# A bias table made at the beginning of the projection, and a second weight tile loaded across each stage boundary

**Trace summary.** The page is one execution under the profiler, slowest core; times in us unless marked ns, Lnnn a source line. Parts: engine busy times, 40 slices in busy tenths (PEclk is TensorE's granted clock), DMA queues, the critical chain, the costliest instruction groups (busy, mean ns, idle before and its releaser), DMA issues. The chain is left out here.

```text
span 3320.2 us, 48465 instructions
## 1 busy us (share of the span) xinstructions
PE 3139.8 (95%) x17905; PEld 2957.9 (89%) x17925; DVE 1303.1 (39%) x2453; ACT 916.7 (28%) x1898; POOL 1034.8 (31%) x773
## 2 busy tenths in 40 slices
PE   5999999999999999979999799987998999899997
PEld 4999999999999989979999788876878999888875
DVE  5000553746476639910000166444863212120411
ACT  5111222121323132111111355443653111131422
POOL 1222121112232322222222375535752222133453
PEclk7999999999999999989999899997999999999999
DMA  4222222222232332244222453346435333253442
GB/s 147 64 77 78 64 81 73 57 76 80 75 93 77 87 88 79 61 124 111 73 86 82 137 157 103 91 111 152 117 96 179 114 116 107 88 213 107 148 149 99
DMA packets 432083, 341.55 MB, mean 103 GB/s; under 512 B 37244, under 2 KB 391644, under 8 KB 428428
## 3 DMA queue, kind: packets, MB, share of 16 engines
q1 hardware_dynamic: 398992, 275.97, 29.7%
q10 hardware_dynamic: 32956, 63.77, 6.0%
HBM read 264.25 MB, written 75.48 MB: 102 GB/s over the span
## 5 line engine op out<-in xcount | busy, mean ns | idle before, releaser
L447 POOL TENSOR_TENSOR w_in_tile_lo<-w_in_tile_raw,w_in_tile_hi 128x512 fp32r<-128x512 f32 x316 | 410.8, 1301 | 1402.7 <-ACT w_in_tile_hi L467 1402.7
L574 PE MATMUL banks<-h_early_hi,w_in_tile_hi 128*128 128x384 f32 (+1 forms) x2528 | 648.8, 337 | 6.3 <-POOL w_in_tile_lo L447 3.8
L574 PE MATMUL banks<-h_early_hi,w_in_tile_lo 128*128 128x384 f32 (+1 forms) x2528 | 645.6, 336 | 0.0
L574 PE MATMUL banks<-h_early_lo,w_in_tile_hi 128*128 128x384 f32 (+1 forms) x2528 | 645.4, 336 | 0.0
L467 ACT CAST w_in_tile_hi<-w_in_tile_raw 128x512 fp32r<-128x512 f32 x316 | 196.1, 621 | 1269.4 <-PE banks L574 1153.3
L574 PEld LDWEIGHTS banks<-h_early_hi,w_in_tile_hi 128*128 128x128 f32 (+1 forms) x2528 | 439.7, 188 | 16.1 <-issue 7.7
L574 PEld LDWEIGHTS banks<-h_early_hi,w_in_tile_lo 128*128 128x128 f32 (+1 forms) x2528 | 440.0, 188 | 0.6
L574 PEld LDWEIGHTS banks<-h_early_lo,w_in_tile_hi 128*128 128x128 f32 (+1 forms) x2528 | 439.8, 188 | 0.5
L741 DVE MAX8 top<-score 128x8 f32<-128x384 f32 (+6 forms) x224 | 247.1, 1103 | 33.0 <-DVE score L744 1.1
L2299 POOL TENSOR_TENSOR w_out_tile_lo<-w_out_tile_raw,w_out_tile_hi 128x512 fp32r<-128x512 f32 x128 | 175.8, 1378 | 221.8 <-ACT w_out_tile_hi L2309 221.8
L744 DVE MATCH_REPLACE8 score<-top,score 128x384 f32<-128x384 f32 (+6 forms) x224 | 242.9, 1084 | 0.0
(11 more groups left out here) (238 smaller groups left out, 4925.3 us busy)
## 6 DMA issues: line engine op xcount, KB each, us to landing
w_in_tile_raw<-in_w_in SPq DMA_DIRECT2D x440, 256.0 KB, 2.9
w_out_tile_raw<-in_w_out SPq DMA_DIRECT2D x128, 256.0 KB, 3.0
product<-spill ACTq DMA_DIRECT2D x46, 544.0 KB, 3.3
u_b<-product SPq DMA_DIRECT2D x32, 544.0 KB, 6.3
product<-spill ACTq DMA_DIRECT2D x32, 384.0 KB, 2.5
merged<-u_b ACTq DMA_DIRECT2D x16, 544.0 KB, 7.4
x_rows<-in_x_prompt SPq DMA_DIRECT2D x8, 1024.0 KB, 5.3
b_q_raw<-product SPq DMA_DIRECT2D x32, 256.0 KB, 4.6
```

The lines of the kernel that those rows point to most:

```text
L447: pool.tensor_tensor(s.w_lo[:, q, :, :], s.w_raw[:, q, :, :], s.w_hi[:, q, :, :].bitcast(F32), ALU.subtract).then_inc(lo_made, 1)
L574: last = pe.matmul(ps[0:m, 3 * slot + c, 0:w], w_[:, q, kq, 0:m], tokens, start=(k == 0 and w_ is s.w_hi and h_ is s.h_hi), stop=(k == KT ...
```

**Old kernel.**

| | before |
|---|---|
| median of three runs | 3323.03 us |
| profiled execution | 3322.01 us, span 3320.2 us |
| granted TensorE clock, mean | 0.973 |
| TensorE busy | 3139.8 us (95%) |
| weight load busy | 2957.9 us (89%) |
| VectorE, ScalarE, GpSimd busy | 1303.1, 916.7, 1034.8 us |
| DMA | 341.55 MB, 103 GB/s over the span |

**Computes.**

```python
p = einsum('btd,dp->btp', rmsnorm(x), w_in)        # one projection: q, k, v, indexer, z, gates
qa,ka,va,qi,wi,ki,za,qb,kb,vb,zb,ga,gb = split(p)
score = einsum('bths,bth->bts', relu(qi . ki), wi) # indexer; each query keeps its top 256 keys
o_a = softmax(qa . k_selected + bias_a[t5_bucket(key_pos - query_pos)]) @ v_selected
o_b = softmax(qb . k_window  + bias_b[t5_bucket(key_pos - query_pos)], sink) @ v_window
m = sigmoid(ga) * (o_a*silu(za)) @ w_br_a + sigmoid(gb) * (o_b*silu(zb)) @ w_br_b
y = rmsnorm(x + m @ w_out)
```

**Modification.** The mark "bias line" moves from the 11th-last place of the plan to the one in front of the tile that carries the scores of block 2, the first block scored. The loads of table and one-hot move to "prompt keys"; ScalarE issues the 24 x 128 x 384 store right at the mark; VectorE waits for that store before its first addition into `score`. What else stood at the old mark becomes "load the sample", one tile later. For the late gates, each stage now also loads the raw quarters of the second tile of the next one, and waits for them before it ends.

```diff
-            (QA, 2, "copy", None), (QA + 2 * P, 1, "copy", 2), (QA + 3 * P, 3, "copy", None),
+            (QA, 2, "copy", None), "bias line", (QA + 2 * P, 1, "copy", 2), (QA + 3 * P, 3, "copy", None),
...
-            (GA + 20 * P, 2, "early", NB), (QB + 9 * P, 1, "copy", None), (GA + 22 * P, 8, "early", None),
-            "bias line", (GA + 30 * P, 2, "early", None),
+            (GA + 20 * P, 2, "early", NB), (QB + 9 * P, 1, "copy", None), (GA + 22 * P, 9, "early", None),
+            "load the sample", (GA + 31 * P, 1, "early", None),
             "turn the sample", (ZA, NB, "silu", None), (ZB, NB, "silu", None)]
...
                 elif what == "prompt keys":
+                    sp.dma_start(table, rel_bias).then_inc(consts_in, 16)
+                    sp.dma_start(hot, one_hot).then_inc(consts_in, 16)
...
-                elif what == "bias line":
+                elif what == "load the sample":
                     store_mask(NB)
-                    sp.dma_start(table, rel_bias).then_inc(consts_in, 16)
-                    sp.dma_start(hot, one_hot).then_inc(consts_in, 16)
...
-            load_tile(n_tiles, 0, 0, late_tile)
+            for k in range(2):
+                load_tile(n_tiles + k, 0, 0, late_tiles[k])
+            for q in range(QUARTERS):
+                sp.wait_ge(w_in_q[q], 16 * (n_tiles + 1))
...
                 elif what == "bias line":
+                    act.wait_ge(line_out, 1)
+                    act.dma_start(s.lines[:], line.unsqueeze(1).to_broadcast([H_A + H_B, P, RELS])).then_inc(line_stored, 16)
+                elif what == "load the sample":
                     act.wait_ge(mask_made, len(blocks))
                     load_kv(SEQ, DEC)
...
-                    act.wait_ge(line_out, 1)
-                    act.dma_start(s.lines[:], line.unsqueeze(1).to_broadcast([H_A + H_B, P, RELS])).then_inc(line_stored, 16)
...
                 elif what == "bias line":
                     pe.wait_ge(consts_in, 32)
+                    pe.wait_ge(nat_copied, 3)
                     pe.matmul(ps[0:H_A + H_B, 7, 0:RELS], table, hot, start=True, stop=True).then_inc(line_done, 1)
...
-                            if k == 0 and b > blocks[0]:
+                            if k == 0 and b == blocks[0]:
+                                dve.wait_ge(line_stored, 16)
+                            elif k == 0:
                                 dve.wait_ge(mask_made, blocks.index(b))
...
+    def load_rest(self, sp):
+        for n in range(min(QUARTERS * len(self.columns), self.steps_before[-1] // 4 + 7), QUARTERS * len(self.columns)):
+            t, q = divmod(n, QUARTERS)
+            sp.wait_ge(self.w_lo_made, n - 7)
+            src = self.w_in[0, q * KQ * P:(q + 1) * KQ * P, self.columns[t]:self.columns[t] + P]
+            sp.dma_start(self.s.w_raw[:, q, :, :], src.rearrange("(k p) c -> p k c", p=P)).then_inc(self.w_loaded[q], 16)
+        for q in range(QUARTERS):
+            sp.wait_ge(self.w_loaded[q], 16 * (len(self.columns) - 2))
...
-                attend_prompt(nc, s, outs["p_a_v"][0, 0], ins["rel_bias"], ins["w_in"], of_prompt, of_sample[:1])
+                            ins["cache_b_v"], outs, of_prompt[:2])
+                attend_prompt(nc, s, outs["p_a_v"][0, 0], ins["rel_bias"], ins["w_in"], of_prompt, of_sample[:2])
```

More of the change, by code:

```diff
@@ L250, in _, with project @@
                     last.then_inc(turned, 1)
-def project(nc, s, w_in, cache_kidx, rel_bias, one_hot, cache_b_k, cache_b_v, outs, late_tile):
+def project(nc, s, w_in, cache_kidx, rel_bias, one_hot, cache_b_k, cache_b_v, outs, late_tiles):
     ps, pT = s.ps, s.pT
     plan = [(QI, 2, "copy", None), "natural", (QI + 2 * P, 6, "copy", None), "prompt keys",
-            (QA, 2, "copy", None), (QA + 2 * P, 1, "copy", 2), (QA + 3 * P, 3, "copy", None),
+            (QA, 2, "copy", None), "bias line", (QA + 2 * P, 1, "copy", 2), (QA + 3 * P, 3, "copy", None),
             (QA + 6 * P, 1, "copy", 3), (QA + 7 * P, 4, "copy", None), (QA + 11 * P, 1, "copy", 4), (QB, 4, "copy", None),
@@ L527, in _ @@
                         act.wait_ge(kv_stored, 16 * (SAMPLE_STORES + BLOCK_STORES * NB + 2))
-                        act.wait_ge(line_stored, 16)
                     else:
@@ L751, in _ @@
                     dve.tensor_copy(line, ps[0:H_A + H_B, 7, 0:RELS]).then_inc(line_out, 1)
-                    dve.wait_ge(line_out, 1)
+                elif what == "load the sample":
+                    dve.wait_ge(mask_made, len(blocks))
                     dve.sem_inc(kv_copied, 1)
@@ L785, in __init__ @@
         self.tiles = len(columns)
+        self.split = QUARTERS * (self.tiles + (1 if following else 0))
         assert self.steps_before[-1] == self.tiles * KT and max(points) <= 12 and min(points) >= 0
@@ L791, in __init__, with quarters @@
         self.stored = semaphores(nc, ctx, f"late_stored0_{tag}", f"late_stored1_{tag}")
-    def quarters(self, p, ahead):
-        return range(*(min(4 * len(self.columns), self.steps_before[x] // 4 + ahead) if x >= 0 else QUARTERS for x in (p - 1, p)))
+    def quarters(self, p, ahead, ready, end):
+        return range(*(max(ready, min(end, self.steps_before[x] // 4 + ahead)) if x >= 0 else ready for x in (p - 1, p)))
     def load(self, sp, p):
-        for n in self.quarters(p, 7):
+        for n in self.quarters(p, 7, 2 * QUARTERS, QUARTERS * len(self.columns)):
             t, q = divmod(n, QUARTERS)
-            if t > 1:
-                sp.wait_ge(self.w_lo_made, n - 7)
+            sp.wait_ge(self.w_lo_made, n - 7)
             src = self.w_in[0, q * KQ * P:(q + 1) * KQ * P, self.columns[t]:self.columns[t] + P]
             sp.dma_start(self.s.w_raw[:, q, :, :], src.rearrange("(k p) c -> p k c", p=P)).then_inc(self.w_loaded[q], 16)
+    def load_rest(self, sp):
+        for n in range(min(QUARTERS * len(self.columns), self.steps_before[-1] // 4 + 7), QUARTERS * len(self.columns)):
+            t, q = divmod(n, QUARTERS)
+            sp.wait_ge(self.w_lo_made, n - 7)
+            src = self.w_in[0, q * KQ * P:(q + 1) * KQ * P, self.columns[t]:self.columns[t] + P]
+            sp.dma_start(self.s.w_raw[:, q, :, :], src.rearrange("(k p) c -> p k c", p=P)).then_inc(self.w_loaded[q], 16)
+        for q in range(QUARTERS):
+            sp.wait_ge(self.w_loaded[q], 16 * (len(self.columns) - 2))
     def split_hi(self, act, p):
-        for n in self.quarters(p, 4):
+        for n in self.quarters(p, 4, QUARTERS, self.split):
             t, q = divmod(n, QUARTERS)
             act.wait_ge(self.w_used, n - 3)
-            act.wait_ge(self.w_loaded[q], 16 * t)
+            if t > 1:
+                act.wait_ge(self.w_loaded[q], 16 * (t - 1))
             act.copy(self.s.w_hi[:, q, :, :], self.s.w_raw[:, q, :, :]).then_inc(self.w_hi_made, 1)
     def split_lo(self, pool, p):
-        for n in self.quarters(p, 4):
+        for n in self.quarters(p, 4, QUARTERS, self.split):
             q = n % QUARTERS
@@ L819, in splits_done @@
     def splits_done(self, pool, p):
-        made = self.quarters(p, 4).stop - QUARTERS
+        made = self.quarters(p, 4, QUARTERS, self.split).stop - QUARTERS
         if made:
@@ L1012, in _ @@
                 gates.load(sp, p)
+            gates.load_rest(sp)
             for g in range(groups - 2, groups):
@@ L2494, in build @@
                     project(nc, s, ins["w_in"], ins["cache_a_kidx"], ins["rel_bias"], ins["one_hot"], ins["cache_b_k"],
-                            ins["cache_b_v"], outs, of_prompt[0])
-                attend_prompt(nc, s, outs["p_a_v"][0, 0], ins["rel_bias"], ins["w_in"], of_prompt, of_sample[:1])
+                            ins["cache_b_v"], outs, of_prompt[:2])
+                attend_prompt(nc, s, outs["p_a_v"][0, 0], ins["rel_bias"], ins["w_in"], of_prompt, of_sample[:2])
                 attend_sample(nc, s, ins["cache_a_k"], ins["cache_a_v"], outs["s_a_v"][0, 0], ins["rel_bias"], ins["w_in"], of_sample,
-                              of_b[:1])
+                              of_b[:2])
                 s.u_b = inner.enter_context(nc.sbuf_tensor("u_b", [P, KT // 2, T], F32, side="right"))
```

**After the run.** The edit cost 0.79% of the run time.

| | before | after |
|---|---|---|
| median | 3322.86 us (4 runs, 3319.51 to 3327.1) | 3349.51 us (4 runs, 3348.39 to 3351.12) |
| ratio | | 1.0079, 95% interval 1.0066 to 1.0092 |
| span of the profiled execution | 3320.2 us | 3349.3 us |
| granted TensorE clock, mean | 0.973 | 0.969 |

The change makes the kernel 0.8% slower, some 27 us.

What follows compares the result with a forecast made beforehand. It took TensorE to bound the kernel where the change acts, so only its waits count: -21 - 15 + 6 + 30 = 0, perhaps -2 for the clock. It predicted 3321 us, 8 times in 10 within 3306 to 3335.

Steps and rivals of the forecast that it cites:

- its largest term: First score addition of block 2 waits for the store: TensorE stands some 27 us, plus 3 us slower clock, +30 us.
- The prediction's own case of a slower kernel: Store takes its 38 us again, queries load late behind it, gates give back only half: 3334 us.
- The step under that size that failed: At the new place: the store, about 38 us beside weight loads, would take 30 us with less beside it.
- all 20 us of missing busy time in that stretch: Old bias line: the 16.6 us wait for the one-hot matrix goes, none returns; about -21 us with slower clock.
- 15 us less waiting: Three late-gate stages: TensorE's 17.6 us wait for lo weights shrinks, the raw second tile being there already; -15 us.
- 6 us more at the boundaries: Two of three stage boundaries grow by about 3 us each, the last quarter loading only after its buffer is split.
- the forecast's own sum: Whole kernel: -21 - 15 + 6 + 30 = 0, so the change nearly cancels itself.
- further 2 us: Stage beginnings: perhaps -2 us for the clock, on top of a sum of 0.

**Why the prediction was wrong.**

The main cause: the change puts the bias line in front of the first scored block in every engine's program, and there TensorE stands twice, 11.1 us for weights that SyncE loads late and 32.2 us for the store of the lines; with the slower clock behind each, the work after it is 49.1 us late. What the change gains elsewhere, 16.5 us at the old place and 6 to 8 us in the late gates, does not pay for that. With both waits taken away (the queries split in front of the line, VectorE's wait for the store moved to block 6) and everything else of the change kept, the kernel took 3301.56 us against 3349.51.

Two steps of the forecast failed most. Its sum has no term at all for the wait of 11.1 us, which was worth 14.6 us with what hung on it; and its largest term, 30 us for the wait for the store, rests on a store that gets faster with less traffic beside it. The store did not, and this wait was worth 35.3 us.

- **The missing step** was the wait of 11.1 us in front of the other. The sum has what waits at the mark, and nothing for what stands behind the mark in VectorE's program. The splits of the first block's queries stand there; they had run at 292 and 299 us, well ahead of need, and the mark pinned them behind a product that TensorE reaches at 329.9. Through the query buffer this stopped SyncE for 44.7 us, through SyncE the weights, and through ScalarE the store itself, issued at 343.90 instead of about 332. With the queries split in front of the line, and the wait for the store kept, the changed kernel took 3334.93 us: 14.6 us less. The prediction's own case of a slower kernel, 3334 us, named late queries, but behind the store and without a price; they came in front of it, and the measured time is 15 us above that case.
- **That the wait for the store would be the largest new cost was right, its size was not.** The prediction took 30 us for the store, which gave 27 us of waiting and 3 us of slower clock. With the wait moved to block 6 the changed kernel took 3314.19 us, so this wait is worth 35.3 us; it is 32.2 us long in the trace.
- **The step under that size that failed** is that the store, which took about 38 us beside weight loads, would take 30 us with less traffic beside it. The 38 us were read from the DMA share, which weight loads and spills kept up until 1510 us; the store's own last packet ended at 1507.8, so it took 35.4 us. In the changed kernel it had the queues to itself for some 24 us of its time and took 35.6. It moved at 143 GB/s beside weight loads and at 145 GB/s alone, with a DMA share of 0.69: the other traffic had filled room that the store left free. So 35 us was the term to use; why the store goes no faster stays open. The Trainium skill, page "DMA: Bandwidth & Descriptors", section "Why a DMA increments its semaphore by 16 and not by 1", says that a DMA is spread over the largest number of engines, at most 16, that divides the slowest dimension of both sides. For the 24 lines an estimate by that page is 12 of the 16 engines, a share of 0.75 at most; the trace has 0.69 with nothing beside it, which agrees, but no run here changed the number of lines.
- **The old place gave 16.5 us, not 21.** The prediction put all 20 us of missing busy time in that stretch down to the wait for the table and held that nothing would come back. But 3.8 us of them are another wait, behind the 16.6 us, for weights that SyncE loads only when the sample's mask is stored. That order is unchanged, and the wait stays: 4.4 us in the changed kernel.
- **The gates gave the net that was forecast, but not in the parts that were forecast.** 15 us less waiting and 6 us more at the boundaries were put in, 9 us net; the second raw tile alone, with the bias line as it was, gave 8.2 us (ratio 0.9977, interval 0.9968 to 0.9986). In its trace 6.0 us of waiting went (17.6 to 11.6, of which 4.4 now end with ScalarE's copy of a gate) and 3.1 us came at the boundaries (16.1 to 19.2). These rows account for 3 us; the profiled execution was itself only 4.4 us shorter than the one before, and the rest of the 8.2 us stays open.

With the new place at 48 to 49 us in place of 30, and the old at 16.5 in place of 21, the forecast's own sum (-16.5, -8, +48 to +49) comes to about +24 us; +26.6 was measured. No row shows the further 2 us that the forecast took off for the clock at stage beginnings. The difference that is left is within the spread of single runs, and open.

**What to carry to other kernels.**

A mark moved in a plan that every engine runs in order moves it past other work on each engine. For each engine, list the work behind the new place that used to run ahead of it, and which buffer that work releases: one early wait on VectorE held a load queue, the weights behind it, and the very store that was waited for. A wait that guards a shared buffer belongs no earlier than the first write that overlaps what is still being read. Here moving it from the first scored block to the fifth, whose columns do not reach the line either, turned the change from 0.8% slower to 0.3% faster, and with the queries split first to 0.65% faster.

**What was not expected of the hardware.**

The store of 24 lines, 4.7 MB, takes the same time with the queues to itself as beside other traffic: 35.5 us, at 145 GB/s and a DMA share of 0.69, where it goes on alone, and 35.4 us in the kernel before, beside weight loads and spills. With the wait moved to block 6 it took 36.9 us, in windows that moved 175 to 204 GB/s in all with TensorE busy throughout. The weight loads beside it are what slows: from issue to landing, 344 to 388 us of that kernel (count, KB each, median us),

```profile
w_in_tile_raw<-in_w_in SPq DMA_DIRECT2D x8, 256.0 KB, 9.8
```

against 2.9 us over the whole kernel before. They were issued early enough that TensorE did not wait for them. The length of such a transfer is then no sign of crowded queues.
